# First mixer: the triangular solve cut into pieces, chunk Grams written compactly, and the two heads of a pair alternating on TensorE

## The chip, the core and the metric

The kernel runs on one core of one Trainium2 chip. The metric is the device time of one execution in microseconds (us); the time of a kernel is the median of its runs. Engine names are those of the profile: PE is TensorE, PEld its weight loads, DVE VectorE, ACT ScalarE, POOL GpSimd, SP SyncE. A number such as L1754 is a line of the kernel before.

## What is computed

Two blocks of layers follow each other: the first has two layers, the second one. Only the first layer's mixer (the first mixer) is changed. It runs an RWKV-7 recurrence over 528 tokens (16 learned ones and 512 of the sequence) for 8 heads of width 64:

```
def step(S, inp):
    r_t, w_t, k_t, v_t, kk_t, a_t = inp
    sa = jnp.einsum('bhvk,bhk->bhv', S, -kk_t)
    S = (S * w_t[:, :, None, :]
         + sa[..., None] * (kk_t * a_t)[:, :, None, :]
         + v_t[..., None] * k_t[:, :, None, :])
    o = jnp.einsum('bhvk,bhk->bhv', S, r_t)
    return S, o
```

The inputs r, k, v, the decay w and a come from one matrix product of the normalised input, h @ w_in, with each token mixed with the one before it; o is then normalised per head, gated, joined with a pooling branch and projected.

## The kernel before

**Chunked form.** The recurrence is run in chunks of 32 tokens (CH). Tokens lie in five blocks: block 0 holds the 16 learned tokens (META), blocks 1 to 4 hold 128 tokens, that is four chunks each. Within a chunk the tokens' mutual effect is a strictly lower triangular matrix per head, whose inverse (identity plus matrix) is wanted. All 32 pairs of a block and a head are solved at once, with one chunk on each quarter of the 128 partitions.

**The matrices.** On PE, `lab(i)` multiplies, for block i and each head, all 128 tokens with all 128 (L954); DVE's `lab_in` copies the four 32x32 squares on the diagonal out, masked (L2038). `Lab` is transposed in 32x32 squares (L2095), and `solve` runs over steps i = 1 to 30: at each, one product of 31 - i rows by i columns into `tmp` (L1754) and one addition of the same size (L1756), so the size rises from 30 elements to 240 and falls back to 30. The result is transposed into `Tc` (L2102). Block 0's small matrices are solved in the same way in 14 steps on POOL and land in `Tc0` (L2107).

**The order of work.** Every engine has its own program, written out by hand, and runs it in that order; waits are on semaphores. PE first makes the 18 output tiles of h @ w_in in groups L420; ACT evicts each, and DVE mixes it with its shifted self, `mix(k)`, two instructions (L2015, L2016). PE's `first_after` puts the small products between tiles. After the last tile PE waits for `kr`, which DVE tells once the last four mixes and POOL's products `kp2` (three for each of four tiles, L2358 to L2360) are done. Then PE makes four products for the gate and four for the bonus (L420, with `sml` and with `kks`).

**Pre-loop.** Block 0 goes through: `turn_tok` (transposes, L1004), `gram` (L1018; evicted and masked by DVE's `gram_in`, L2118 or L2123), `yy` (L1034), `u0` (L1062), `rkv` (L1103), `key_vals` (L1073), `beta_u` (L1083), `tu` (L1111); then block 1's four `gram`, its `yy`, `zz` (L1045, which needs `TB`, spread from `Tc` by POOL's `expand`, L2369) and `u0`.

**Loop.** For each of the 16 chunks of blocks 1 to 4, PE runs L1160 (state into the chunk), `key_vals`, `beta_u` and `state_out` (L1092), and in between the next block's `turn_tok`, `gram`, `yy`, `tu`, `zz`, `u0`. ACT and DVE evict the two halves of u (`u_in`), and DVE updates the state (`state`).

**Heads and pairs.** Four pairs p of two heads j fill the 128 partitions: head j has partitions 64j to 64j + 63. A float32 matmul stands in the trace as two rows, called passes here. In `lab` and `state_out` the inner loop is over j; in L1160, `gram`, `zz`, `key_vals` and `beta_u` it is over p or over the three products, so all of head group 0 comes before head group 1. L1160 and `gram` read the two heads from different input partitions; `zz`, `key_vals` and `beta_u` read the same input partitions and write different output partitions:

```
for j in range(2):
    for p in range(4):
        mm = pe.matmul(ps[64 * j:64 * j + 64, 2, p * 64:(p + 1) * 64], tok[rows, i % 2, 0, nat(p, j)],
                       Us[rows, 4 * j + p, :], start=False, stop=p == 3)
```

**Accumulators.** `acc_open` gives out three slots of two PSUM banks in turn, and waits until the slot's last user was evicted. `prep_bank` does the same for banks 0 and 1 (semaphores pb0, pb1).

## Time and profile before

| | us |
|---|---|
| runs shown | 3241.11, 3247.61, 3248.25 |
| median | 3247.61 |
| profiled execution | 3249.64 |
| its span | 3247.9 |
| PE busy in it | 2749.3 (85%) |
| DVE busy | 1516.6 (47%) |
| ACT busy | 936.3 (29%) |
| POOL busy | 83.2 (3%) |

The span runs from the first to the last recorded instruction; 1.7 us of the profiled execution lie around it. All times inside an execution are counted from the span's start. The first mixer's part after h @ w_in's last tile runs from about 174 to 428 us. Busy time says how long an engine had something in work, and a matmul's end is modelled; what a stage costs is read from the chain of waits and from who waited for whom. PEclk is the granted clock of TensorE as a share of its full 2.4 GHz; in a single stretch it is 1.00 or 0.50.

### The profile page before, as it was taken

Reading aid. Unit: us, or ns where it says so; the run is one execution under the profiler, and the core shown is the slowest. Engines: PE = TensorE matmul, PEld = TensorE weight load, DVE = VectorE, ACT = ScalarE, POOL = GpSimd, SP = SyncE. Lnnn points to the kernel's source line nnn. Section 1 sums busy time; section 2 is a strip of 40 time slices with the busy share of each in tenths; the row PEclk is TensorE's granted clock in tenths of the full one; section 3 lists DMA queues with packets and bytes.
Section 4 is the critical chain, followed back from the end, with each engine's and each line's share of the span. In section 5 each row is a group of like instructions: output and inputs, shape, how many; then the busy total and the mean of one; then the engine's idle time right before and its main releaser. Section 6 shows DMA issues by size and latency. Waiting matters only on the chain.

```text
span 3247.9 us, 38134 instructions
## 1 busy us (share of the span) xinstructions
PE 2749.3 (85%) x15692; PEld 1734.6 (53%) x15692; DVE 1516.6 (47%) x2253; ACT 936.3 (29%) x1487; POOL 83.2 (3%) x90
## 2 busy tenths in 40 slices
PE   6959987999889899679999797754776788889997
PEld 4748876888678555334444243532443336534443
DVE  4854327542363323436522463465444343467742
ACT  4212132222222322222222233212444124333321
POOL 0620000000000000000000000000000000000000
PEclk9967588999999555589999898766998899999999
DMA  3100010222212000012222121000001114012221
GB/s 129 66 0 27 27 53 27 105 105 104 78 39 100 26 0 1 0 52 75 96 100 97 49 104 67 1 0 14 1 28 52 38 67 156 27 52 104 96 89 62
DMA packets 27725, 187.97 MB, mean 58 GB/s; under 512 B 3072, under 2 KB 3584, under 8 KB 6048
## 3 DMA queue, kind: packets, MB, share of 16 engines
q1 hardware_dynamic: 27072, 183.75, 15.7%
q8 instruction: 124, 2.03, 0.3%
q10 hardware_dynamic: 480, 1.79, 0.2%
q14 instruction: 49, 0.40, 0.0%
HBM read 183.43 MB, written 2.10 MB: 57 GB/s over the span
## 4 chain that ended last, share of the span: by engine, by line
PE 72%; DVE 19%; ACT 5%; issue 2%; DMA 1%; DVEq 0%; ACTq 0%; SPq 0%
PE ps L423 35%; PE ps L420 19%; PE ps L1231 2%; DVE wk L517 2%; PE ps L1233 1%; ACT wsp L393 1%; DVE hn L373 1%; DVE wk L529 1%; PE ps L887 1%; DVE wsp L404 1%; DVE wk L1920 1%; PE ps L815 1%; PE ps L1230 1%; PE ps L1018 1%; DVE wk L1926 1%
## 5 line engine op out<-in xcount | busy, mean ns | idle before, releaser
L423 PE MATMUL ps<-hn,wsp 128*128 128x512 f16 x3120 | 687.6, 383 | 39.5 <-DVE hn L373 32.8
L404 DVE SCALAR_TENSOR_TENSOR wsp<-raw_w,wsp 128x2048 f16<-128x2048 f32 (+1 forms) x176 | 390.0, 2216 | 515.7 <-ACT wsp L393 510.8
L423 PEld LDWEIGHTS ps<-hn,wsp 128*128 128x128 f16 x3120 | 306.0, 99 | 422.6 <-issue 40.4
L423 PE MATMUL ps<-big,wsp 128*128 128x512 f16 (+2 forms) x2304 | 465.6, 364 | 16.8 <-issue 14.1
L420 PE MATMUL ps<-hn,wsp 128*128 128x264 f16 x3552 | 416.3, 280 | 32.2 <-DVE hn L373 32.1
L420 PEld LDWEIGHTS ps<-hn,wsp 128*128 128x128 f16 x3552 | 351.3, 99 | 96.5 <-issue 29.7
L393 ACT ACTIVATE wsp<-raw_w 128x2048 f16<-128x2048 f32 (+1 forms) x176 | 324.7, 1845 | 170.1 <-PE ps L420 68.3
L423 PEld LDWEIGHTS ps<-big,wsp 128*128 128x128 f16 (+1 forms) x2304 | 230.7, 100 | 246.6 <-issue 21.3
L420 PE MATMUL ps<-big,wsp 128*128 128x264 f16 x1920 | 218.1, 277 | 0.0
L420 PEld LDWEIGHTS ps<-big,wsp 128*128 128x128 f16 x1920 | 188.4, 98 | 29.5
L410 ACT ACTIVATE wk<-ps 128x512 f32<-128x512 f32 (+2 forms) x116 | 69.0, 595 | 401.9 <-PE ps L423 401.2
L423 PE MATMUL ps<-wk,cst 128*128 128x512 f32 (+1 forms) x154 | 99.0, 789 | 71.1 <-ACT wk L494 70.9
L410 ACT ACTIVATE big<-ps 128x528 f32<-128x528 f32 (+2 forms) x96 | 54.5, 567 | 344.0 <-PE ps L420 190.5
L1313 ACT ACTIVATE wk<-ps 128x528 f32<-128x528 f32 (+1 forms) x64 | 38.7, 604 | 265.4 <-PE ps L420 135.8
L2279 DVE TENSOR_REDUCE wk<-ps 128x1 f32<-128x144 f32 (+3 forms) x64 | 32.5, 508 | 174.2 <-PE ps L1233 174.1
L1763 DVE TENSOR_TENSOR wk<-wk 128x528 f32<-128x528 f32 (+1 forms) x64 | 44.8, 701 | 137.1 <-ACTq L224 135.0
L423 PEld LDWEIGHTS ps<-wk,cst 128*128 128x128 f32 x154 | 34.3, 254 | 133.4 <-issue 84.5
L887 PE MATMUL ps<-cst,wk 128*128 128x128 f32 x192 | 40.7, 310 | 73.2 <-DVE wk L1926 69.8
L420 PE MATMUL ps<-wk,cst 128*128 128x264 f32 x176 | 53.9, 464 | 44.4 <-ACT wk L494 44.4
L1775 DVE TENSOR_TENSOR h<-h,wk 128x512 f32<-128x512 f32 x24 | 16.6, 692 | 159.9 <-ACTq L224 159.6
L1231 PE MATMUL ps<-big 64*128 64x128 f32 (+3 forms) x128 | 90.0, 805 | 0.0
L1920 DVE TENSOR_REDUCE wk<-ps 128x1 f32<-128x128 f32 (+2 forms) x80 | 38.3, 478 | 96.4 <-PE ps L817 68.3
(330 smaller groups left out, 2993.9 us busy)
## 6 DMA issues: line engine op xcount, KB each, us to landing
raw_w<-slabs SPq DMA_DIRECT2D x166, 1024.0 KB, 5.5
raw_w<-slabs SPq DMA_DIRECT2D x8, 384.0 KB, 5.1
h<-xin SPq DMA_DIRECT2D x1, 2112.0 KB, 8.1
out<-hn SPq DMA_DIRECT2D x8, 256.0 KB, 2.8
big<-memx ACTq DMA_DIRECT2D x1, 1024.0 KB, 5.0
cst<-consts SPq DMA_DIRECT2D x1, 979.5 KB, 9.7
sml<-small SPq DMA_DIRECT2D x1, 768.0 KB, 11.5
wk<-ropes ACTq DMA_DIRECT2D x1, 528.0 KB, 3.6
```

What stands on the lines that cost most here:

```text
L393: L.fin(L.eng.activation(wsp[:, n % NW, 0, lo:hi], raw_w[:, q % 2, 0:hi - lo], ACT.Copy, scale=WSCALE), "hi")
L404: L.fin(L.eng.scalar_tensor_tensor(wsp[:, n % NW, 1, lo:hi], raw_w[:, q % 2, 0:hi - lo], WSCALE, wsp[:, n % NW, 0, lo:hi], ALU.mult, ALU.s ...
L410: return L.eng.activation(dst, src, ACT.Copy, scale=1.0 / WSCALE)
L420: m = L.eng.matmul(ps[:rows, b + z, 0:T0 // 2], lhsT, rhs[:, z * (T0 // 2):(z + 1) * (T0 // 2)], start=start, stop=stop)
L423: return L.eng.matmul(ps[:rows, b, 0:T], lhsT, rhs, start=start, stop=stop)
L517: L.step(L.eng.reciprocal(rs[:, 0:T], rs[:, 0:T]))
L887: mm = L.eng.transpose(ps[:, 6, b * P:(b + 1) * P], Pm[:, n % 2, b * P:(b + 1) * P], ident)
L1231: pe.matmul(ps[:, b + 1, 0:(i + 1) * P], q, qkv[c * 64:(c + 1) * 64, 8 + hd, META:META + (i + 1) * P], start=True, stop=False)
L1313: evac(L, cnt, T, lambda v: act.activation(halves(sq[:, m % 2, 0:T], T), v, ACT.Relu, scale=1.0 / WSCALE))
L1763: L.step(L.eng.tensor_tensor(sc[:, m % 2, 0:T], sq[:, m % 2, 0:T], sq[:, m % 2, 0:T], ALU.mult))
L1920: L.step(dve.tensor_reduce(stm[:, n % 2, 2:3], ps[:, b, 0:keys], AX, ALU.max))
L2279: L.step(dve.tensor_reduce(stt[:, n % 2, 4 + c:5 + c], flat[:, lo:hi], AX, ALU.max))
```

## The change

- `lab` becomes `lab_meta` and `lab_chunks`, both after tile 11: 128 matmuls of 32 by 32 instead of 32 of 128 by 128, written so that all squares lie in one slot in their final place. DVE takes them with two masked copies instead of 32, then transposes.
- Block 0's solve moves from POOL to DVE, between mix 12 and mix 13.
- The big solve is cut: steps 1 to 8 before the last four mixes; 9 to 13 and 14 to 18 around block 0's u eviction; the rest in four pieces behind block 1's four Gram evictions. Then comes the transpose into `Tc`.
- Since the solve's memory is still in use by then, block 0's Y and U have buffers of their own, and `zz(1)` comes before `yy(1)` on PE and ACT.
- The gate's products no longer wait for `kr`, only the bonus products do; ACT waits for `kp2` before it evicts the gate over data that POOL reads.
- In L1160, `gram`, `zz`, `key_vals` and `beta_u` the inner loop is over the two heads j.

```
-CONST = [("ident", 128), ("ones", 128), ("bsel", 2), ("bones", 128), ("gram", 384), ("own", 4),
+CONST = [("ident", 128), ("ones", 128), ("bsel", 2), ("bones", 128), ("gram", 384), ("own", 4), ("lmask", 32),
...
+    c["lmask"] = (i[:, None] % CH < np.arange(CH)[None]) * -1.0
...
         Tc = s_c(32, CH)
+        s_c.at = mid + 4400
         PC = s_c(4, NCH)
...
+        Ys0 = otmp[:, 0, :].rearrange("p (a b) -> p a b", a=8)
+        Us0 = sml[:, 0, :].rearrange("p (a b) -> p a b", a=8)
...
-            def lab(i):
...
+            def lab_meta():
+                L.take("ab")
+                b = acc_open(L, cnt, "lab0")
...
+                L.put(mm, "acc_full")
+            def lab_chunks():
+                b = acc_open(L, cnt, "lab")
+                for i in range(4):
+                    for p in range(4):
+                        for q in range(4):
+                            t = slice(META + P * i + CH * q, META + P * i + CH * q + CH)
+                            at = (4 * i + p) * CH
+                            for j in range(2):
+                                rows = slice(64 * j, 64 * j + 64)
+                                mm = pe.matmul(ps[CH * q:CH * q + CH, b + j, at:at + CH], Ba[rows, p, t], Aa[rows, p, t],
+                                               start=True, stop=True)
                 L.put(mm, "acc_full")
...
                 if k == 11:
-                    lab(1)
-                    lab(2)
-                if k == 12:
-                    lab(3)
-                    lab(4)
-                if k == 13:
-                    lab(0)
+                    lab_meta()
+                    lab_chunks()
             gemm_grid(L, cnt, 8, 18, n1, T0, src="hn", after=first_after)
-            L.take("kr")
             L.take("tgg")
             for j in range(4):
                 b = acc_open(L, cnt)
                 L.put(mm_T(L, b, sml[:, 1, j * P:(j + 1) * P], y(13), T0, True, True), "acc_full")
+            L.take("kr")
             for j in range(4):
...
-                    for j in range(2):
-                        rows = slice(64 * j, 64 * j + 64)
-                        t = slice(s, s + n)
-                        for z, (l, r) in enumerate(((Ba, Rk), (Kk, Aa), (Kk, Rk))):
+                    t = slice(s, s + n)
+                    for z, (l, r) in enumerate(((Ba, Rk), (Kk, Aa), (Kk, Rk))):
+                        for j in range(2):
+                            rows = slice(64 * j, 64 * j + 64)
                             mm = pe.matmul(ps[0:n, j, at + z * n:at + (z + 1) * n], l[rows, q, t], r[rows, q, t],
                                            start=True, stop=True)
                 L.put(mm, "rgr")
...
                 pe.wait_ge(sem("rtok"), 3 + 4 * i)
                 pe.wait_ge(sem("tb"), i)
                 prep_bank(k)
-                for j in range(2):
-                    for p in range(4):
+                for p in range(4):
+                    for j in range(2):
                         mm = pe.matmul(ps[64 * j:64 * j + 64, k, p * P:(p + 1) * P], tok[:, i % 2, 3, nat(p, j)],
                                        TB[:, 4 * j + p, :], start=True, stop=True)
                 L.put(mm, "rz")
...
                 n = BLOCKS[i][1]
                 pe.wait_ge(sem("ryd"), i + 1)
                 if i == 0:
-                    pe.wait_ge(sem("tc"), 1)
                     pe.wait_ge(sem("tc0"), 1)
...
-                for j in range(2):
-                    for p in range(4):
+                for p in range(4):
+                    for j in range(2):
                         pe.matmul(ps[64 * j:64 * j + 64, 2, p * 64:(p + 1) * 64], tok[rows, i % 2, 1, nat(p, j)],
                                   tok[rows, i % 2, 2, nat(p, j)], start=p == 0, stop=False)
...
-                for j in range(2):
-                    for p in range(4):
+                for p in range(4):
+                    for j in range(2):
                         mm = pe.matmul(ps[64 * j:64 * j + 64, 2, p * 64:(p + 1) * 64], tok[rows, i % 2, 0, nat(p, j)],
-                                       Us[rows, 4 * j + p, :], start=False, stop=p == 3)
+                                       (Us if i else Us0)[rows, 4 * j + p, :], start=False, stop=p == 3)
                 L.put(mm, "rS")
...
             turn_tok(1, 3, 0)
             for p in range(4):
                 gram(1, p)
+            zz(1, 1)
             yy(1, 0)
-            zz(1, 1)
             u0(1)
...
-                    for j in range(2):
-                        for p in range(4):
+                    for p in range(4):
+                        for j in range(2):
                             mm = pe.matmul(ps[CH * q:CH * q + w, 4 + j, p * 64:(p + 1) * 64],
                                            Zb[64 * j:64 * j + 64, i % 2, p, CH * q:CH * q + w],
                                            St[64 * j:64 * j + 64, c % 2, p, :], start=False, stop=p == 3)
-                        L.put(mm, f"ru{j}")
+                            if p == 3:
+                                L.put(mm, f"ru{j}")
                     key_vals(i, c, q, w)
...
+            act.wait_ge(sem("kp2"), 4)
             for j in range(4):
                 evac(L, cnt, T0, lambda v: act.copy(halves(Xt[0][:, j, :], T0), v))
...
             tok_in(1, 3, 0)
+            z_in(1, 1)
             y_in(1, 0)
-            z_in(1, 1)
...
-        def solve(L, T, Lm, tmp, n, rows):
+        def solve(L, T, Lm, tmp, n, rows, at=1, to=CH):
             eng = L.eng
-            L.step(eng.tensor_copy(T[0:rows], Lm[0:rows]))
-            flat = T[0:rows].rearrange("p a b -> p (a b)")
-            L.step(eng.memset(flat[:, 0:(n - 1) * CH + n:CH + 1], 1.0))
-            for i in range(1, n - 1):
+            if at == 1:
+                L.step(eng.tensor_copy(T[0:rows], Lm[0:rows]))
+                flat = T[0:rows].rearrange("p a b -> p (a b)")
+                L.step(eng.memset(flat[:, 0:(n - 1) * CH + n:CH + 1], 1.0))
+            for i in range(at, min(to, n - 1)):
...
+            def lab_in():
+                b, free = acc_named(L, "lab")
+                v = ps[:, b:b + 2, :].rearrange("p z (a c) -> p z a c", a=16)
+                m = C("lmask").unsqueeze(1).to_broadcast([P, 16, CH])
+                L.step(tt(Lab[:, 0:16, :], v[:, 0], m, ALU.mult))
+                L.fin(tt(Lab[:, 16:32, :], v[:, 1], m, ALU.mult), free)
...
             L.step(dve.memset(Lab0[0:32, :, :], 0.0))
-            lab_in(1)
-            lab_in(2)
+            lab_in_meta()
+            L.step(dve.transpose(Lt0[0:32, :, :], Lab0[0:32, :, :].rearrange("p u t -> p t u")))
+            lab_in()
+            L.step(dve.transpose(Lt, Lab.rearrange("p u t -> p t u")))
             mix(12)
-            lab_in(3)
-            lab_in(4)
+            solve(L, Tt0, Lt0, tmpT0, META, 32)
+            L.fin(dve.transpose(Tc0[0:32].rearrange("p u t -> p t u"), Tt0[0:32]), "tc0")
             mix(13)
-            lab_in(0)
-            L.step(dve.transpose(Lt0[0:32, :, :], Lab0[0:32, :, :].rearrange("p u t -> p t u")))
-            L.tell("kraw")
-            L.step(dve.transpose(Lt, Lab.rearrange("p u t -> p t u")))
-            solve(L, Tt, Lt, tmpT, CH, P)
+            solve(L, Tt, Lt, tmpT, CH, P, 1, 9)
             for k in range(14, 18):
                 mix(k)
             L.take("kp2", 4)
             L.tell("kr")
             L.step(dve.tensor_copy(PC, E[:, :, CH - 1::CH]))
-            L.fin(dve.transpose(Tc.rearrange("p u t -> p t u"), Tt), "tc")
             for j in range(4):
                 b, free = acc_named(L, f"bon{j}")
                 L.fin(tt(halves(Xt[1][:, j, :], T0), bank(b, T0), halves(y(8 + j), T0), ALU.mult), free)
-            L.take("s0")
...
             gram_in(0, 0)
+            solve(L, Tt, Lt, tmpT, CH, P, 9, 14)
             u_in(0, 0, META)
+            solve(L, Tt, Lt, tmpT, CH, P, 14, 19)
             state(0)
             for p in range(4):
                 gram_in(1, p)
+                solve(L, Tt, Lt, tmpT, CH, P, 19 + 3 * p, 22 + 3 * p)
+            L.fin(dve.transpose(Tc.rearrange("p u t -> p t u"), Tt), "tc")
...
-            pool.wait_ge(sem("kraw"), 3)
-            solve(L, Tt0, Lt0, tmpT0, META, 32)
-            L.tell("s0")
             pool.wait_ge(sem("kraw"), 2)
...
-                    u = 8 * (i - 1) + 4 * a
+                    u = 16 * a + 4 * (i - 1)
```

The other hunks put the new buffers in and cut `lab_in` to two functions. The rows below are the programs of the engines in order; the change's own line numbers are higher by 3 to 16.

**VectorE at the last four mixes.** Before, the end of the solve (L1754 product, L1756 addition) and the mixes (L2015, L2016):

```order
L1754 TENSOR_TENSOR wk<-wk 128x58
L1756 TENSOR_TENSOR wk<-wk 128x2x29
L1754 TENSOR_TENSOR wk<-wk 128x30
L1756 TENSOR_TENSOR wk<-wk 128x30
L2015 TENSOR_TENSOR wk<-big 128x528
L2016 SCALAR_TENSOR_TENSOR big<-wk,par,big 128x528
```

Now the same place (L1767 and L1769 are the solve, L2028 and L2029 the mix):

```order
L1767 TENSOR_TENSOR wk<-wk 128x184
L1769 TENSOR_TENSOR wk<-wk 128x23x8
L2028 TENSOR_TENSOR wk<-big 128x528
L2029 SCALAR_TENSOR_TENSOR big<-wk,par,big 128x528
L2028 TENSOR_TENSOR wk<-big 128x528
L2029 SCALAR_TENSOR_TENSOR big<-wk,par,big 128x528
```

The mixes stood behind step 30 (30 elements) and now stand behind step 8 (184 elements).

**VectorE at block 1's Gram evictions.** Before (L2145 the state of block 0, L2123 the twelve masked evictions, L2155 the next block's work):

```order
L2145 TENSOR_TENSOR wk<-ps,wk 128x256
L2123 TENSOR_TENSOR wk<-ps,cst 128x2x128 x12
L2155 TENSOR_REDUCE wk<-ps 16x4 x2
L2156 TENSOR_SCALAR wk<-wk 16x8
L2158 TENSOR_TENSOR otmp<-ps,wk 16x4x64 x2
```

Now (L2147 the state, L2125 the evictions of one pair):

```order
L2147 TENSOR_TENSOR wk<-ps,wk 128x256
L2125 TENSOR_TENSOR wk<-ps,cst 128x2x128 x3
L1767 TENSOR_TENSOR wk<-wk 128x228
L1769 TENSOR_TENSOR wk<-wk 128x12x19
L1767 TENSOR_TENSOR wk<-wk 128x220
L1769 TENSOR_TENSOR wk<-wk 128x11x20
L1767 TENSOR_TENSOR wk<-wk 128x210
L1769 TENSOR_TENSOR wk<-wk 128x10x21
L2125 TENSOR_TENSOR wk<-ps,cst 128x2x128 x3
```

Three steps of the solve stand behind each pair's eviction; the transpose into `Tc` (L2212) follows the last.

**TensorE before the loop,** with the semaphores waited for. Before (L1018 the last Gram, L1034 `yy`, L1045 `zz`, L1062 `u0`):

```order
L1018 MATMUL ps<-big 128x128 [waits pb1,pb0]
L1018 MATMUL ps<-wk,big 128x128
L1018 MATMUL ps<-big 128x128 x2
L1018 MATMUL ps<-wk,big 128x128
L1018 MATMUL ps<-big 128x128
L1034 MATMUL ps<-hn,wk 128x64 [waits pb0,rtok,rgm]
L1034 MATMUL ps<-hn,wk 128x64 x7
L1045 MATMUL ps<-big,hn 64x128 [waits pb1,tb,rtok]
L1045 MATMUL ps<-big,hn 64x128 x7
L1062 MATMUL ps<-wk,big 128x64 [waits ryd]
```

Now (L1029, L1056, L1045, L1072):

```order
L1029 MATMUL ps<-big 128x128 [waits pb1,pb0]
L1029 MATMUL ps<-big 128x128
L1029 MATMUL ps<-wk,big 128x128 x2
L1029 MATMUL ps<-big 128x128 x2
L1056 MATMUL ps<-big,hn 64x128 [waits pb1,tb,rtok]
L1056 MATMUL ps<-big,hn 64x128 x7
L1045 MATMUL ps<-hn,wk 128x64 [waits pb0,rtok,rgm]
L1045 MATMUL ps<-hn,wk 128x64 x7
L1072 MATMUL ps<-wk,big 128x64 [waits ryd]
```

`zz`, the one that waits for POOL's tb, has moved ahead of `yy`, and each of a Gram's three products is made for both heads before the next.

## Rows read from the trace of the kernel before

**Rows 1.** Busy time of the engines in three stretches of the first mixer's second half.

```profile
core 0: us, PE busy (x) PEld busy (x) DVE busy (x) ACT busy (x) POOL busy (x), PEclk, DMA share, GB/s
208.45:251.67 43.22, 32.71 (x269) 28.69 (x270) 9.97 (x26) 6.25 (x11) 0.00 (x0) 0.61 0.00 1
251.67:295.49 43.82, 41.26 (x405) 37.51 (x406) 18.99 (x38) 8.83 (x18) 2.11 (x2) 0.69 0.14 49
388.08:427.92 39.84, 33.31 (x314) 27.87 (x314) 15.61 (x32) 8.37 (x17) 0.00 (x0) 0.63 0.00 1
```

**Rows 2.** Waits between 174 and 210 us: total, times, longest (us).

```profile
PE ps L420 <- DVEq L224: 24.7, 1, 24.7
```

**Rows 3.** Timeline of VectorE, 155 to 232 us: start, duration, instruction.

```profile
156.05 1.96 DVE L2095 STREAM_TRANSPOSE wk<-wk 128x1024 f32<-128x1024 f32 x1
158.04 0.69 DVE L1748 COPY wk<-wk 128x1024 f32<-128x1024 f32 x1
...
167.68 1.22 DVE L1756 TENSOR_TENSOR wk<-wk 128x228 f32<-128x228 f32 x1
...
183.64 0.40 DVE L1756 TENSOR_TENSOR wk<-wk 128x234 f32<-128x234 f32 x1
...
192.40 0.71 DVE L2015 TENSOR_TENSOR wk<-big 128x528 f32<-128x528 f32 x1
...
197.78 0.77 DVE L2016 SCALAR_TENSOR_TENSOR big<-wk,par,big 128x528 f32<-128x528 f32 x1
...
230.07 1.34 DVE L2123 TENSOR_TENSOR wk<-ps,cst 128x256 f32<-128x256 f32 x3 [5.41 <-PE ps L1018]
```

**Rows 4.** Timeline of GpSimd, 60 to 400 us.

```profile
167.52 1.11 POOL L2358 TENSOR_TENSOR wk<-wk,big 128x528 f32<-128x528 f32 x1 [0.24 <-POOL wk L1756]
...
182.18 1.17 POOL L2360 TENSOR_TENSOR big<-big 128x528 f32<-128x528 f32 x1
204.88 2.19 POOL L2369 TENSOR_TENSOR big<-wk,cst 128x512 f32<-128x512 f32 x2 [21.53 <-ACTq L224]
```

**Rows 5.** Timeline of TensorE, 119 to 204 us.

```profile
132.15 2.06 PE L954 MATMUL ps<-wk,big 64*128 64x128 f32 x32
...
143.91 2.08 PE L954 MATMUL ps<-wk,big 64*128 64x128 f32 x16 [1.41 <-DVE wk L2038]
...
152.27 21.77 PE L420 MATMUL ps<-hn,wsp 128*128 128x264 f16 x192
...
203.82 3.72 PE L420 MATMUL ps<-wk,cst 128*128 128x264 f32 x16
```

**Rows 6.** Chain of waits, 296 to 325 us: start, length, what.

```profile
315.29 0.99 PE ps L1092 x16
316.28 2.17 PE ps L1018 x12
318.45 1.42 PE ps L1160 x16
319.87 1.52 PE ps L1073 x16
```

**Rows 7.** Matmuls of L1073 in progress during two tenths of a microsecond.

```profile
320.06:320.16 0.10, 0.10 (x3) 0.50 0.00 0
320.49:320.59 0.10, 0.10 (x6) 0.50 0.00 0
```

**Rows 8.** Groups of TensorE, 251.67 to 427.9 us: busy us, mean ns of one.

```profile
L1083 PE MATMUL ps<-wk,hn 32*64 32x64 f32 x256 | 21.0, 275 | 0.7 <-DVE wk L2134 0.7
L1160 PE MATMUL ps<-wk,sml 64*32 64x64 f32 x256 | 19.4, 269 | 0.0
L1073 PE MATMUL ps<-hn 32*64 32x64 f32 x256 | 19.2, 258 | 0.0
...
L1034 PE MATMUL ps<-hn,wk 128*128 128x64 f32 x48 | 11.0, 424 | 0.0
L1062 PE MATMUL ps<-wk,big 128*128 128x64 f32 x48 | 9.6, 384 | 0.0
L1045 PE MATMUL ps<-big,hn 128*64 128x128 f32 x48 | 8.6, 428 | 0.0
```

More of the change, by code:

```diff
@@ L943, in key_back @@
                     L.put(mm, "acc_full")
-            def lab(i):
-                if i == 1:
-                    L.take("ab")
-                s, n = BLOCKS[i]
-                b = acc_open(L, cnt, f"lab{i}")
+            def lab_meta():
+                L.take("ab")
+                b = acc_open(L, cnt, "lab0")
                 for p in range(4):
@@ L953, in lab @@
                         rows = slice(64 * j, 64 * j + 64)
-                        mm = pe.matmul(ps[0:n, b + j, p * P:p * P + n], Ba[rows, p, s:s + n], Aa[rows, p, s:s + n],
+                        mm = pe.matmul(ps[0:META, b + j, p * P:p * P + META], Ba[rows, p, 0:META], Aa[rows, p, 0:META],
                                        start=True, stop=True)
+                L.put(mm, "acc_full")
[10 more added lines that the diff above has]
+                                               start=True, stop=True)
                 L.put(mm, "acc_full")
@@ L1061, in u0 @@
                         lhsT = Tc0[0:n, 4 * j + p, 0:n] if i == 0 else TB[:, 4 * j + p, :]
-                        mm = pe.matmul(ps[0:n, 4 + j, p * 64:(p + 1) * 64], lhsT, Ys[0:n, 4 * j + p, :],
+                        mm = pe.matmul(ps[0:n, 4 + j, p * 64:(p + 1) * 64], lhsT, (Ys if i else Ys0)[0:n, 4 * j + p, :],
                                        start=p == 0, stop=i == 0 and p == 3)
@@ L1111, in tu @@
                         mm = pe.matmul(ps[0:n, 3 + 3 * j, p * 64:(p + 1) * 64], RBm[0:n, i % 2, 4 * j + p, 0:n],
-                                       Us[0:n, 4 * j + p, :], start=False, stop=p == 3)
+                                       (Us if i else Us0)[0:n, 4 * j + p, :], start=False, stop=p == 3)
                 L.put(mm, "ro")
@@ L1572, in y_in @@
                 L.take("ry")
-                L.fin(act.copy(Ys[0:n, :, :], ps[0:n, k, :].rearrange("p (a b) -> p a b", a=8)), "ryd")
+                L.fin(act.copy((Ys if i else Ys0)[0:n, :, :], ps[0:n, k, :].rearrange("p (a b) -> p a b", a=8)), "ryd")
                 L.tell(f"pb{k}")
@@ L1585, in u_in @@
                 L.take("u0" if i == 0 else "ru0")
-                L.fin(act.copy(Us[rows, 0:4, :], ps[rows, 4, 0:256].rearrange("p (a b) -> p a b", a=4)), "rua")
+                L.fin(act.copy((Us if i else Us0)[rows, 0:4, :], ps[rows, 4, 0:256].rearrange("p (a b) -> p a b", a=4)), "rua")
             def o_square(i):
@@ L2020, in key_scaled, with lab_in_meta @@
                 L.fin(ts(Aa[:, j, :], y(4 + j), V("ev_k_k", j), None, ALU.mult), "kkd")
-            def lab_in(i):
-                n = BLOCKS[i][1]
-                b, free = acc_named(L, f"lab{i}")
+            def lab_in_meta():
+                b, free = acc_named(L, "lab0")
                 v = ps[:, b:b + 2, :].rearrange("p z (a c) -> p z a c", a=4)
-                m = C("gram")[:, P:2 * P]
-                if i == 0:
-                    o = Lab0[0:META, 0:8, :].rearrange("p (z a) t -> p z a t", z=2)
-                    for z in range(2):
-                        ins = tt(o[:, z], v[0:META, z, :, 0:META],
-                                 m[0:META, 0:META].unsqueeze(1).to_broadcast([META, 4, META]), ALU.mult)
-                        L.fin(ins, free) if z else L.step(ins)
-                    return
-                for q in range(4):
-                    R = slice(CH * q, CH * q + CH)
-                    for z in range(2):
-                        ins = tt(Lab[R, 8 * (i - 1) + 4 * z:8 * (i - 1) + 4 * z + 4, :], v[R, z, :, CH * q:CH * q + CH],
-                                 m[R, CH * q:CH * q + CH].unsqueeze(1).to_broadcast([CH, 4, CH]), ALU.mult)
-                        if q == 3 and z:
-                            L.fin(ins, free)
-                        else:
-                            L.step(ins)
+                m = C("lmask")[0:META, 0:META].unsqueeze(1).to_broadcast([META, 4, META])
+                o = Lab0[0:META, 0:8, :].rearrange("p (z a) t -> p z a t", z=2)
+                L.step(tt(o[:, 0], v[0:META, 0, :, 0:META], m, ALU.mult))
+                L.fin(tt(o[:, 1], v[0:META, 1, :, 0:META], m, ALU.mult), free)
+            def lab_in():
[4 more added lines that the diff above has]
+                L.fin(tt(Lab[:, 16:32, :], v[:, 1], m, ALU.mult), free)
             mix(0)
@@ L2105, in _ @@
                 L.fin(tt(halves(Xt[1][:, j, :], T0), bank(b, T0), halves(y(8 + j), T0), ALU.mult), free)
-            L.take("s0")
-            L.fin(dve.transpose(Tc0[0:32].rearrange("p u t -> p t u"), Tt0[0:32]), "tc0")
             def gram_in(i, p):
@@ L2133, in u_in @@
                 L.take("u0" if i == 0 else "ru1")
-                L.fin(dve.tensor_copy(Us[rows, 4:8, :],
+                L.fin(dve.tensor_copy((Us if i else Us0)[rows, 4:8, :],
                                       ps[rows, 5, 0:256].rearrange("p (a b) -> p a b", a=4)), "rud")
```

## The prediction

> **What bounds the kernel now.** I read the windows first, then who waited for whom, then the timelines around the longest wait, last the chain. In the two measured blocks of the loop PE is busy 41.3 of 43.8 us and 33.3 of 39.8 us, at a mean granted clock of 0.69 and 0.63 [rows 1]; DVE and ACT are busy less than half of either. The loop is bound by PE, and by how quickly one matmul follows another. Ahead of it stands one large hole: after its last tile (152.27 + 21.77 = 174.0) PE waits 24.7 us for DVE, until 198.7 [rows 2, 5]. DVE spends these on the solve, which lasts until 192.40, and on four mixes, done at 197.78 + 0.77 = 198.55 [rows 3]. Only then come the gate's four products and, at 203.82, the bonus products [rows 5]. Neither solve is needed that early. Between the two lies the pre-loop, 208.45 to 251.67, with PE busy 32.7 of 43.2 us [rows 1].
>
> **A. The hole: bonus products at 180.1 instead of 203.8 (-23.7 us).**
> - Before the tiles end: PE's first Gram products for the solve stood at 132.15 (2.06 us for two blocks at that clock) and 143.91 (2.08 us for one) [rows 5], with waits for DVE between. Now 136 small matmuls, each in two passes, stand at 132.15 after tile 11. Their price is in no row; by the nearest group that alternates heads, 16 passes in 0.99 us [rows 6], 272 passes take 17 us at 1.20 GHz and half that if the engine is at full clock, as it was for the group at 132.15. These pass 32 columns each, L1092 passes 64, so half of either is the lower end. I take 6 us, between 4.5 and 9, so that the tiles go on at 138.5. Six tiles at 21.77 / 4 = 5.44 each then end at 171.1, and the gate's products, which wait for nothing any more, at 176.2. On DVE sixteen copies a time become two; those, the two transposes (1.96 and less) and the memset are done before tile 12 arrives.
> - DVE from tile 12 (evicted about 144.7): mix 12 (1.5), the small solve of 28 operations of at most 56 elements, put at 0.25 since 234 elements took 0.40, with 0.6 for its copy (0.69 for the large one [rows 3]) and 1.0 for its transpose (together 8.6), mix 13 (1.5), the large solve's copy (0.7 [rows 3]) and ones: 157.3. Then steps 1 to 8, 16 products and additions.
> - POOL's twelve `kp2` products (167.52 to 183.35, 15.8 us [rows 4]) need the last key tile, about 156.4, since POOL has no small solve ahead of them any more. So they again lie beside DVE's solve and end at 172.2. Beside them an addition of 228 elements took 1.22 us, after them one of 234 took 0.40 [rows 3, 4]. 12 of the 16 operations at a pitch of 1.25 and four at 0.4 reach 173.8; four mixes (192.40 to 198.55, 6.2) reach **kr at 180.0**. Without any stretching the last mix would wait for tile 17 and the gate's products would end last, 176.2; with all 16 and some mixes stretched, 185. I keep -27.6 and -18.8 as ends. ACT's new wait for `kp2` (172.2) ends before the first gate product is ready, so it costs nothing; if POOL were over 4 us late, the gate's evictions, the bonus products behind them in the three slots and all that follows would be late with it.
>
> **B. The pre-loop: 43.2 to 47.7 us (+4.5).** The rest of the solve lies here now. Steps 19 to 30 take 184.08 to 192.40, 8.3 us [rows 3], and stand between four evictions of three products, 1.34 each [rows 3] (for each pair 1.34, then 2.5 to 1.5 of solve). Then the transpose into `Tc` (1.96), and POOL's expansion, 2.19 for two [rows 4]. From the first eviction to `tb`: 5.4 + 8.3 + 2.0 + 2.2 = 17.9. Behind it on PE stand `zz`, `yy`, `u0` of block 1, a third of 8.6, 11.0 and 9.6 each [rows 8], that is 9.1 in sum with `zz` alternating: 27.0 from the first eviction to the loop, where it was 251.67 - 230.07 = 21.6. Steps 9 to 18 (20 operations at 0.44, 8.8) are ahead of that eviction; DVE waited 5.41 just before it [rows 3] and was busy only 10.0 of the 43.2 us [rows 1], so the cover is there, but up to 3.4 might show. Block 0's own alternating groups give some 1.5 back. I take -0.9 for the two, so 43.2 + 5.4 - 0.9 = 47.7; ends +2 (PE at full clock behind `tb`) and +9 (the steps show, PE at half clock).
>
> **C. The loop: 176.3 to 155.2 us (-21).** L1092, which alternates the heads, takes 0.99 for its 16 passes, L1160, which doesn't, 1.42, in one chain at the same clock [rows 6]: ratio 0.70. For `gram`: 16 alternating passes of `lab` took 2.08 at half clock [rows 5], so 12 would take 1.56, against 2.17 [rows 6]: 0.72. Applied to the loop's busy times [rows 8]: L1160 19.4, -5.8; L1073 19.2, -5.8; L1083 21.0, -6.3; `zz` 8.6, -2.4; twelve `gram` at some 1.9 (2.17 at half clock, 1.64 at the loop's mean), -6.4. Sum -26.7. PE's idle share (2.6 us in the first block, 6.5 in the last [rows 1]) shows that DVE, ACT or POOL end the wait in places; there a shorter product only lengthens the wait. I take off 5.5 for that: **-21**. Ends: -12, if the products that write different output rows gain nothing (first rival), -27 if nothing is hidden.
>
> The rest: the constants grow by 32 x 128 x 4 bytes, 16 KB, 0.3 us at the start by the 49 GB/s of a block [rows 1], and at most that. No other transfer is added; the DMA share in the loop is at most 0.14 [rows 1], so I expect no late weights from 40 us saved.
>
> **Sum.** -23.7 + 4.5 - 21 = -40.2 from the profiled execution's 3249.6: 3209.4. The median of the runs is 2.0 us below that execution, so I state **3207**. About 0.2%, 6.5 us, is what a measurement of this kernel can tell from no change.
>
> **The rivals.**
> 1. *Only groups whose heads read different input partitions gain* (L1160, `gram`). `key_vals`, `beta_u` and `zz` then keep their 14.5, 11.5 of it after hiding: 3219. Against it: while L1073 passes from head group 0 to 1, with the same input partitions and other output columns, 6 matmuls are in progress instead of 3 [rows 7]. For it: no group of the trace alternates in output columns alone. Chance 0.12. The Trainium skill, "TensorE: Matmul & The Clock Gate", Part 3, "What overlaps and what doesn't", says that a weight load overlaps matmuls in flight only where the row groups differ. By that rule this rival holds, and rows 7 speak against it.
> 2. *The loop is granted more clock.* Its mean is 0.66; the stretches differ by 0.06 without a change in the work [rows 1]. At 0.76 the loop would take 155.2 x 0.66 / 0.76 = 134.8: 3187. For it: that spread. Against it: PE was already busy 94% in a block at 0.69. Chance 0.18.
> 3. *The loop is granted less,* as the same passes take less time: at 0.58, 176.6 us, nothing gained in C: 3228. Chance 0.07. A kr at 185 alone would give 3212 and is inside my range.
> 4. *Slower: alternating output columns serialise.* If each pass of L1073 and L1083 waited for the one before, a group of 16 would take 16 x 0.27 = 4.4 [rows 8] instead of 0.84 (0.70 of 19.2 / 16): 32 groups, +114 us, 3321. It decides from a group of 2.1 us upward (0.84 + 40.2 / 32). The overlap in rows 7 speaks against it. Chance 0.03.
>
> That the change does nothing of what it says I exclude: the hole is a single wait, and what it waits for has moved.
>
> **Range and chances.** My forecast has 0.60; with its own ends, not all on one side at once, it runs from 3196 to 3219. The range, 3184 to 3228, takes in the first three rivals at their values and leaves out the fourth, the tails of the second and third and of the unknown clock, some 0.2. Faster 0.95; slower 0.04 (the fourth rival and a clock that falls further with kr late); 0.01 lies between.
>
> **What would show it.** Right: PE's wait ahead of the bonus products is 1 to 9 us, not 24.7; DVE's solve operations are 1.2 to 1.4 only beside POOL's; DVE is in solve pieces between Gram evictions and PE waits some 5 us for `tb`; L1160 has 1.0 and 0.6 per group at the two clocks, L1073 and L1083 1.06 and 0.6, `gram` 1.56 and 0.8; the loop is 150 to 160 us. Wrong in A if the last mix ends after 185; in B if the loop starts over 52 us after the bonus products' end; in C if L1073 stays at 1.5 at half clock, or if the mean granted clock leaves 0.60 to 0.72.

## The result, and the profile after

The changed kernel takes 3234.43 us (median of 14 runs, 3222.63 to 3248.89) where the kernel before takes 3246.97 in the same comparison: a ratio of 0.9966, interval 0.9954 to 0.9978. It is faster, by 0.34%, and not by the 1.2% forecast; 3207 was predicted, and the range ended at 3228. All lines below are of the changed kernel (L1170 is L1160 of before, L1083 `key_vals`, which was L1073, L1093 `beta_u`, which was L1083, L1029 `gram`, L1045 `yy`, L1056 `zz`, L1072 `u0`); where a run adds lines, its own numbers are up to 14 higher.

The windows of the profile come first: from the bonus products to block 0, from there to the loop, and the loop; they answer to [rows 1].

```profile
core 0: us, PE busy (x) PEld busy (x) DVE busy (x) ACT busy (x) POOL busy (x), PEclk, DMA share, GB/s
181.85:189.42 7.57, 6.65 (x17) 4.96 (x18) 3.05 (x5) 0.00 (x0) 0.00 (x0) 0.62 0.00 0
189.42:239.86 50.44, 31.50 (x268) 27.10 (x268) 26.46 (x70) 6.26 (x11) 2.10 (x2) 0.55 0.00 1
239.86:413.18 173.32, 159.12 (x1526) 139.15 (x1526) 70.90 (x144) 37.64 (x71) 6.33 (x6) 0.53 0.07 25
```

In the kernel before, the loop up to the same instruction, the first product behind it, was

```profile
251.67:427.71 176.04, 162.56 (x1525) 145.53 (x1525) 70.92 (x144) 37.61 (x71) 6.32 (x6) 0.65 0.07 25
```

The table compares the two profiled executions (3249.6 and 3238.9 us).

| part, us | before | predicted change | after | measured change |
|---|---|---|---|---|
| start to the bonus products | 203.8 | -23.7 | 181.85 | -22.0 |
| bonus products to block 0's turn | 4.6 | 0 | 7.6 | +2.9 |
| pre-loop | 43.2 | +4.5 | 50.4 | +7.2 |
| loop | 176.0 | -21 | 173.3 | -2.7 |
| from there to the end | 2820.2 | 0 | 2823.9 | +3.7 |
| span | 3247.9 | -40.2 | 3237.1 | -10.8 |

The solve's part came out nearly as forecast. The loop did not, and it makes up 18.3 of the 29.4 us that are missing. Its granted clock is 0.53, against 0.65 before (the prediction put that at 0.66), and it stays at 0.50 from 194.5 us to 341. From run to run, too, the time goes with the clock: the fastest of the 14 runs (3222.6 us) has a mean of 0.862 over the whole program, the slowest (3248.9) 0.852. TensorE's timeline (start, duration, instruction, the wait before it) shows that the groups themselves do nearly what was forecast at either level:

```profile
181.85 6.65 PE L421 MATMUL ps<-wk,cst 128*128 128x264 f32 x16 [5.02 <-DVEq L225]
...
230.00 1.98 PE L1056 MATMUL ps<-big,hn 128*64 128x128 f32 x16 [7.93 <-POOLq L225]
231.90 3.68 PE L1045 MATMUL ps<-hn,wk 128*128 128x64 f32 x16
236.25 3.68 PE L1072 MATMUL ps<-wk,big 128*128 128x64 f32 x16 [0.68 <-ACT wk L1585]
239.86 1.07 PE L1170 MATMUL ps<-wk,sml 64*32 64x64 f32 x16
240.86 1.12 PE L1083 MATMUL ps<-hn 32*64 32x64 f32 x16
...
345.09 0.64 PE L1170 MATMUL ps<-wk,sml 64*32 64x64 f32 x16
345.66 0.68 PE L1083 MATMUL ps<-hn 32*64 32x64 f32 x16
```

The wait ahead of the bonus products is 5.0 us, not 24.7 [rows 2]; L1170 takes 1.07 and 0.64 where 1.0 and 0.6 were expected, L1083 1.12 and 0.68 (1.06 and 0.6), a Gram of one pair 1.66 and 0.94 (1.56 and 0.8). A new wait of 7.9 us stands ahead of `zz`, and the products on both sides of it run at the lower level. VectorE's timeline shows who makes it:

```profile
163.63 1.36 DVE L1769 TENSOR_TENSOR wk<-wk 128x84 f32<-128x84 f32 x1
...
174.41 0.33 DVE L1769 TENSOR_TENSOR wk<-wk 128x168 f32<-128x168 f32 x1
...
180.94 0.77 DVE L2029 SCALAR_TENSOR_TENSOR big<-wk,par,big 128x528 f32<-128x528 f32 x1
...
184.09 0.71 DVE L2109 TENSOR_TENSOR big<-ps,big 128x528 f32<-128x528 f32 x1 [1.99 <-PE ps L421]
...
193.03 1.44 DVE L2120 TENSOR_TENSOR wk<-ps,cst 16x64 f32<-16x64 f32 x6 [3.71 <-PE ps L1029]
...
210.57 1.34 DVE L2125 TENSOR_TENSOR wk<-ps,cst 128x256 f32<-128x256 f32 x3 [4.81 <-PE ps L1029]
...
225.62 1.91 DVE L2212 STREAM_TRANSPOSE wk<-wk 128x1024 f32<-128x1024 f32 x1
```

and GpSimd's the two ends of what it does in that time:

```profile
158.73 1.12 POOL L2361 TENSOR_TENSOR wk<-wk,big 128x528 f32<-128x528 f32 x1 [18.72 <-ACT wk L1565]
...
173.07 1.12 POOL L2363 TENSOR_TENSOR big<-big 128x528 f32<-128x528 f32 x1
227.66 2.18 POOL L2372 TENSOR_TENSOR big<-wk,cst 128x512 f32<-128x512 f32 x2 [53.48 <-DVE wk L2212]
```

The stretched solve operations lie beside GpSimd's products, and the stretching ends with them (1.36 at 163.63, 0.33 at 174.41), as in [rows 3, 4]; the last mix ends at 181.7. VectorE is idle for 2.0, 3.7 and 4.8 us ahead of the bonus, of block 0's and of block 1's first Gram, and then has the last twelve steps behind the Grams, so that the transpose into `Tc` comes at 225.6 and the expansion ends at 229.8.

### The profile page after: what moved, and what is told of

Its sections match the earlier page's. It is cut to its first block, busy times and chain, and to the rows that moved or that the text cites. A ratio compares the mean times of both kernels' runs of the same rounds, so it can differ in the third digit from the quotient of the medians.

```text
span 3237.1 us, 38487 instructions
## 1 busy us (share of the span) xinstructions
PE 2749.6 (85%) x15884; PEld 1729.6 (53%) x15884; DVE 1513.8 (47%) x2253; ACT 936.8 (29%) x1487; POOL 73.1 (2%) x60
## 4 chain that ended last, share of the span: by engine, by line
PE 73%; DVE 19%; ACT 4%; issue 3%; DMA 1%; DVEq 0%; ACTq 0%; POOL 0%; SPq 0%; POOLq 0%
PE ps L424 35%; PE ps L421 19%; PE ps L1242 2%; DVE wk L518 2%; PE ps L1244 1%; DVE hn L374 1%; DVE wk L530 1%; ACT wsp L394 1%; PE ps L891 1%; PE ps L819 1%; DVE wk L1933 1%; PE ps L1241 1%; DVE wsp L405 1%; DVE hn L373 1%; DVE wk L1939 1%
## 5 line engine op out<-in xcount | busy, mean ns | idle before, releaser
L424 PE MATMUL ps<-big,wsp 128*128 128x512 f16 (+2 forms) x2304 | 464.8, 364 | 16.5 <-issue 13.7
L421 PEld LDWEIGHTS ps<-hn,wsp 128*128 128x128 f16 x3552 | 352.8, 100 | 97.5 <-issue 29.4
L394 ACT ACTIVATE wsp<-raw_w 128x2048 f16<-128x2048 f32 (+1 forms) x176 | 324.7, 1845 | 170.5 <-PE ps L421 68.3
L421 PE MATMUL ps<-wk,cst 128*128 128x264 f32 x176 | 56.8, 483 | 49.4 <-ACT wk L495 44.3
```

The costliest lines, as they stand in the source:

```text
L394: L.fin(L.eng.activation(wsp[:, n % NW, 0, lo:hi], raw_w[:, q % 2, 0:hi - lo], ACT.Copy, scale=WSCALE), "hi")
L421: m = L.eng.matmul(ps[:rows, b + z, 0:T0 // 2], lhsT, rhs[:, z * (T0 // 2):(z + 1) * (T0 // 2)], start=start, stop=stop)
L424: return L.eng.matmul(ps[:rows, b, 0:T], lhsT, rhs, start=start, stop=stop)
```

## Experiments

Two theories for the lost clock: **alternation** costs it (theory 1), or TensorE's **waits** ahead of the loop do (theory 2). One table holds all runs; "ahead" is the pre-loop, and loop and clock come from the windows of one profile of each. The runs were made in five sets, each with its own runs of the kernel before, whose median lay between 3242.7 and 3247.0 us. So kernels of different sets are compared by their ratios; a difference of their medians can be off by some 4 us.

| kernel | median us | ratio to before (95% interval) | ahead | loop | clock in it |
|---|---|---|---|---|---|
| changed | 3234.4 | 0.9966 (0.9954 to 0.9978) | 50.4 | 173.3 | 0.53 |
| no_alternation | 3242.1 | 0.9985 (0.9976 to 0.9995) | 50.9 | 176.0 | 0.65 |
| only_alternation | 3241.9 | 0.9974 (0.9962 to 0.9987) | 41.9 | 171.0 | 0.55 |
| keep_waits | 3234.2 | 0.9957 (0.9940 to 0.9973) | 50.5 | 173.5 | 0.53 |
| keep_loop | 3203.0 | 0.9864 (0.9849 to 0.9879) | 50.4 | 141.8 | 0.85 |
| keep_loop_old_order | 3254.1 | 1.0046 (1.0024 to 1.0069) | 50.9 | 189.8 | 0.68 |
| zz_old_order | 3216.4 | 0.9919 (0.9896 to 0.9941) | 51.3 | 151.9 | 0.67 |
| solve_spread | 3234.9 | 0.9968 (0.9952 to 0.9984) | 42.7 | 170.5 | 0.55 |
| keep_loop_before | 3246.8 | 1.0008 (0.9999 to 1.0017) | 44.4 | 176.9 | 0.75 |
| only_zz | 3258.7 | 1.0055 (1.0035 to 1.0074) | 44.1 | 188.2 | 0.58 |
| spread_zz_old | 3220.7 | 0.9933 (0.9910 to 0.9956) | 43.6 | 156.0 | 0.64 |
| spread_keep | 3198.7 | 0.9864 (0.9844 to 0.9883) | 43.6 | 145.8 | 0.84 |
| spread_keep_mixes | 3196.6 | 0.9866 (0.9842 to 0.9890) | 44.3 | 145.8 | 0.84 |
| zz_twice | 3222.2 | 0.9934 (0.9910 to 0.9959) | 49.8 | 153.8 | 0.67 |
| zz_then_wide | 3218.3 | 0.9912 (0.9883 to 0.9941) | 49.6 | 153.0 | 0.67 |

**The change in two halves.** `no_alternation` is the changed kernel with the five hunks that swap the loops over p and j undone; `only_alternation` is the kernel before with these five hunks alone.

> The changed kernel with the heads in the old order in the Gram products, L1170, the key values, beta times u and zz; the solve stays cut and the gate early. Theory 1, alternation itself costs the clock (the same passes packed closer are followed by the lower level): the loop goes back to a mean granted clock of about 0.66 and some 176 us, so the time is that of the changed kernel within 6 us, 3229 to 3241. Theory 2, the waits of TensorE ahead of the loop cost the clock, and the loop goes on at the level it begins with: the clock stays near 0.53, the old order costs about 33 us there, 3260 to 3270.

> The kernel before with the heads alternating in the five groups, nothing else. Theory 1 (alternation costs the clock): the loop's groups take 1.06 and 0.64 us but the granted clock falls to about 0.53, the loop is 173 us and the time 3240 to 3248. Theory 2 (the waits ahead of the loop cost it): the clock stays at about 0.66, the loop takes 150 to 155 us and the time is 3218 to 3228.

The windows of their loops, the first with the old order:

```profile
237.86:413.86 176.00, 162.64 (x1525) 145.85 (x1525) 70.92 (x144) 37.65 (x71) 6.33 (x6) 0.65 0.07 25
```

and the second with the new one and the old solve:

```profile
253.93:424.90 170.97, 155.60 (x1525) 136.21 (x1525) 70.94 (x144) 37.61 (x71) 6.32 (x6) 0.55 0.07 26
```

Theory 1 holds: the clock goes with the order of the heads, not with the solve. TensorE's waits ahead of the loop of `no_alternation` are nearly those of the changed kernel (5.0 us for `kr`, 7.7 ahead of `zz`, against 5.0 and 7.9), and still the clock is 0.65, so theory 2 falls. The median of the first is one microsecond above its range. Each half is worth 4.6 to 4.8 us by the medians, 0.15% and 0.26% by the ratios.

**Filled waits, and wide products in the loop.** `keep(n)` makes n products that nobody reads:

```
+            def keep(n):
+                for _ in range(n):
+                    pe.matmul(ps[:, 7, 0:512], ident.bitcast(F16)[:, 0:P], C("gram").bitcast(F16)[:, 0:512],
+                              start=True, stop=True)
```

`keep_waits` puts `keep(12)` ahead of the wait for `kr` and `keep(6 if p < 3 else 18)` behind the four `gram(1, p)`; `keep_loop` puts `keep(1)` ahead of and behind `key_vals`, ahead of and behind `state_out`.

> The changed kernel with matrix products that nobody reads (128 x 128 by 512 columns, fp16, into a free bank) in TensorE's waits: 12 ahead of the wait for kr, 6 behind each of the first three Grams of block 1, 18 behind the fourth. Theory 2 (the waits cost the clock): zz, yy and u0 of block 1 at the full clock, 5 us less, and a loop at 0.66 or more, 155 us: 3205 to 3215. Theory 1 (alternation costs it): only the 5 us ahead of the loop, 3227 to 3232. If the products themselves delay the rest and raise nothing: 3240 or more.

> The changed kernel with one such product that nobody reads behind L1170, the key values, beta times u and the state's output of every chunk, 64 in all. If the loop's small products are why the lower level is granted, and these wide ones bring the higher one back: 64 times 0.21 us added, the loop at a clock of 0.9 or more, 125 to 140 us: 3190 to 3205. If the clock stays near 0.53: 64 times 0.43 us added less what falls into waits, 3250 to 3262.

`keep_waits` in windows, the pre-loop and the loop, then its `zz` in the timeline:

```profile
186.00:236.50 50.50, 39.53 (x304) 29.27 (x305) 26.45 (x70) 6.25 (x11) 2.11 (x2) 0.68 0.00 1
236.50:409.95 173.45, 158.79 (x1526) 138.80 (x1525) 70.94 (x144) 37.61 (x71) 6.32 (x6) 0.53 0.07 25
```

```profile
226.64 1.97 PE L1063 MATMUL ps<-big,hn 128*64 128x128 f32 x16 [4.65 <-issue]
```

The clock ahead of the loop rose from 0.55 to 0.68, but the 18 products ended 4.65 us too early, `zz` began at half clock again, the pre-loop was as long as ever, and the loop kept 0.53. Since part of the wait was left, this run alone would not have decided against theory 2. Not even the 5 us came, and the time is 2 us above that case: VectorE's steps bound the stretch, as `solve_spread` shows below. `keep_loop` mostly holds the clock (0.85, where 0.9 was expected), and the loop loses 31.5 us with 64 products more in it:

```profile
237.42:379.25 141.83, 127.74 (x1589) 99.09 (x1589) 71.65 (x144) 37.61 (x71) 6.32 (x6) 0.85 0.09 31
```

**The same wide products with the old order, and in the kernel before.**

> The changed kernel with the 64 unread wide products in the loop, and the five groups in the old order of heads: against the same kernel with alternating heads (3203.0) it shows what alternation is worth where the clock is held. If the gain per group is as forecast: about 14 us in the sixteen chunks (0.96, 0.96, 0.88 against 0.68, 0.68, 0.64 at full clock, less what waits hide) and some 6 in Grams and zz, so 3217 to 3225. If alternation is worth nothing even then: 3200 to 3206.

> The kernel before with the same 64 unread wide products in its loop. Against the changed kernel with them (3203.0) it shows what the whole change is worth where the clock is held. If the change's parts are worth what was forecast at equal clock (solve and pre-loop about 17, alternation about 20): 3237 to 3243. If the wide products alone give what the change with them gave: 3212 to 3220.

The loops of the two:

```profile
239.22:429.03 189.81, 178.17 (x1589) 146.52 (x1589) 70.93 (x144) 37.64 (x71) 6.33 (x6) 0.68 0.07 23
```

```profile
253.41:430.29 176.88, 165.07 (x1590) 136.21 (x1589) 70.94 (x144) 37.65 (x71) 6.33 (x6) 0.75 0.07 25
```

Both expectations missed. In the changed kernel with the old order the wide products made the loop 13.8 us longer than without them (189.8 against 176.0 of `no_alternation`), at a clock of 0.68; in the kernel before they gave nothing (0.75, 176.9 us). So their value depends on the order of the groups between them; why, these runs do not show.

**`zz` alone.** Shown is the edit of `zz_old_order`; `only_zz` makes the reverse edit in the kernel before.

```
-                for p in range(4):
-                    for j in range(2):
+                for j in range(2):
+                    for p in range(4):
                         mm = pe.matmul(ps[64 * j:64 * j + 64, k, p * P:(p + 1) * P], tok[:, i % 2, 3, nat(p, j)],
```

> The changed kernel with only zz in the old order of heads. Its two rises of the clock in the kernel before fell into zz or just ahead of it. If zz's longer stretch is what brought the clock back: the loop's mean granted clock is 0.6 or more, the loop 155 to 165 us and the time 3220 to 3228. If it is all the alternating groups together: the clock stays at 0.53 to 0.56, zz costs 0.9 us more four times, 3234 to 3240.

> The kernel before with nothing changed but the heads of zz alternating. If alternating zz alone takes the full clock from the loop (in the runs so far a rise stands within 6 us behind the end of an old-order zz in most cases, and behind no alternating one that began at half clock): the loop's mean clock falls from 0.65 to 0.52 to 0.57, the loop from 176 to 195 to 210 us, the time 3258 to 3280, slower than before. If zz costs the clock only together with the other groups: the clock stays at 0.65, zz saves 2 us, 3240 to 3246.

Windows of `zz_old_order`: the loop, block 2's `zz`, and the 17 us that begin 1.3 us behind it:

```profile
239.26:391.15 151.89, 135.29 (x1526) 118.65 (x1526) 70.95 (x144) 37.65 (x71) 6.33 (x6) 0.67 0.08 29
277.51:280.39 2.88, 2.88 (x18) 2.55 (x17) 1.87 (x5) 0.00 (x0) 0.00 (x0) 0.50 1.01 404
281.70:298.80 17.10, 14.11 (x247) 12.26 (x246) 6.35 (x15) 6.15 (x13) 2.11 (x2) 1.00 0.01 3
```

The same place in the changed kernel, `zz` and the 17 us behind it:

```profile
279.29:281.27 1.98, 1.98 (x18) 1.65 (x17) 1.74 (x5) 0.00 (x0) 0.00 (x0) 0.50 1.02 414
281.27:298.36 17.09, 17.09 (x146) 15.33 (x146) 2.67 (x7) 3.73 (x7) 2.11 (x2) 0.50 0.08 31
```

The kernel before, block 2's `zz` and 17 us behind it:

```profile
290.39:293.27 2.88, 2.88 (x18) 2.55 (x17) 1.87 (x5) 0.00 (x0) 0.00 (x0) 0.50 0.94 364
293.90:310.90 17.00, 15.42 (x222) 13.76 (x222) 5.97 (x14) 5.65 (x12) 2.11 (x2) 1.00 0.01 4
```

And the loop of `only_zz`:

```profile
251.66:439.81 188.15, 176.09 (x1526) 157.46 (x1526) 70.93 (x144) 37.64 (x71) 6.33 (x6) 0.58 0.07 23
```

This is the cause of the lost clock; `zz_old_order` even came out 4 us below its range, and `only_zz` lost less of its loop than expected (188 us, not 195 to 210). A `zz` that is 0.9 us faster loses the full clock for the next 17 us: put back, it gives 18 us by the medians, 15 by the ratios; alternated in the kernel before, it makes that kernel slower by 0.55%. Over all profiles but the two of the next part, the clock rose between 0.6 us ahead of the end of an old-order `zz` and 1.6 us behind it in 18 of 26 cases that began at half clock, and in none of 23 cases of an alternating one. In the kernel before it did so at blocks 1 and 2; at blocks 3 and 4 it rose only 15 to 16 us behind, so an old-order `zz` does not always bring the rise.

**Length or order?** `zz_twice` runs the alternating passes over `[0, 1, 2, 3, 0, 1, 2, 3]`; `zz_then_wide` has `keep(4)` behind each `zz`.

> The changed kernel with zz's sixteen alternating passes made twice, the second time over the same outputs, some 2 us of TensorE more for each of the four blocks. If what brings the clock back is how long TensorE works on zz with all 128 input partitions, whatever the order: the loop at 0.62 or more, 155 to 162 us, 3217 to 3228. If it is that the heads are in the old order: the clock stays at 0.52 to 0.56, 6 to 8 us are added, 3238 to 3246.

> The changed kernel with four unread wide products (128 x 128 by 512 columns) right behind each zz, sixteen in all, 0.43 us each at half clock. If more work of full width at this place is enough to bring the clock back: the loop at 0.62 or more, 152 to 160 us, 3213 to 3226. If only the old order of zz does it: the clock stays at 0.52 to 0.56, 5 to 7 us added, 3236 to 3244.

The loops of the two, `zz_twice` first:

```profile
236.44:390.28 153.84, 137.15 (x1573) 120.39 (x1573) 70.90 (x144) 37.65 (x71) 6.33 (x6) 0.67 0.08 29
```

```profile
236.26:389.24 152.98, 135.62 (x1537) 116.41 (x1537) 70.92 (x144) 37.62 (x71) 6.32 (x6) 0.67 0.09 29
```

The old order is not needed. With more work at this place, useful or not, the clock rose at all 8 of these `zz`, between 0.1 us ahead of their end and 2.9 us behind it, and the loop took 20 us less than the changed kernel's although 1.6 to 1.9 us were added to each block. That the old order brings the rise by its greater length alone fits this, but is not shown: no run gave the alternating `zz` just the 0.9 us that it lacks.

**The solve's steps moved forward.** `solve_spread` uses VectorE's idle time that the timeline above shows:

```
             L.step(dve.tensor_copy(PC, E[:, :, CH - 1::CH]))
+            solve(L, Tt, Lt, tmpT, CH, P, 9, 11)
...
+                if j < 2:
+                    solve(L, Tt, Lt, tmpT, CH, P, 11 + j, 12 + j)
+            solve(L, Tt, Lt, tmpT, CH, P, 13, 17)
...
-            solve(L, Tt, Lt, tmpT, CH, P, 9, 14)
+            solve(L, Tt, Lt, tmpT, CH, P, 17, 22)
             u_in(0, 0, META)
-            solve(L, Tt, Lt, tmpT, CH, P, 14, 19)
+            solve(L, Tt, Lt, tmpT, CH, P, 22, 27)
             state(0)
+            solve(L, Tt, Lt, tmpT, CH, P, 27, 31)
+            L.fin(dve.transpose(Tc.rearrange("p u t -> p t u"), Tt), "tc")
             for p in range(4):
                 gram_in(1, p)
-                solve(L, Tt, Lt, tmpT, CH, P, 19 + 3 * p, 22 + 3 * p)
-            L.fin(dve.transpose(Tc.rearrange("p u t -> p t u"), Tt), "tc")
```

> The changed kernel with the solve's steps 9 to 30 moved forward into the idle time that VectorE has between the bonus products and block 1's first Gram (2.0, 1.05, 1.05, 3.7 and 4.8 us idle there), so that none is left behind the Gram evictions. If the stretch ahead of the loop is bound by VectorE's steps and the expansion behind them, as the filled waits suggest: 50.4 becomes 42 to 45 us, and the time 3225 to 3230. If the steps delay the bonus or block 0 instead: 48 to 52 us, 3232 to 3238.

The pre-loop became 7.8 us shorter, as forecast, but the time stayed at 3234.9 us, where 3225 to 3230 was expected:

```profile
188.37:231.03 42.66, 31.49 (x268) 27.09 (x269) 23.24 (x62) 6.26 (x11) 2.11 (x2) 0.56 0.00 1
...
1970.90:2209.20 238.30, 147.12 (x525) 95.27 (x523) 115.97 (x198) 50.36 (x107) 0.00 (x0) 0.63 0.03 10
```

The second line is a stretch of a later layer, which the change does not touch. The changed kernel does the same work in

```profile
1980.00:2210.00 230.00, 138.79 (x526) 88.51 (x523) 115.98 (x198) 50.36 (x107) 0.00 (x0) 0.65 0.03 10
```

so 8 us go in a place where VectorE's and ScalarE's busy times agree to 0.01 us, while TensorE was busy 8.3 us longer at a lower mean clock. At the first mixer's end this profile was 11.7 us ahead of the changed kernel's, at the program's end 2.1.

**Together.** `spread_zz_old` is `solve_spread` with `zz` in the old order. `spread_keep` is `solve_spread` with the wide products of `keep_loop`, `keep(8)` behind `out_turn` in chunk 2, and `zz` of block 1 in the old order. `spread_keep_mixes` also has

```
-            solve(L, Tt, Lt, tmpT, CH, P, 1, 9)
-            for k in range(14, 18):
+            solve(L, Tt, Lt, tmpT, CH, P, 1, 4)
+            mix(14)
+            solve(L, Tt, Lt, tmpT, CH, P, 4, 5)
+            for k in range(15, 18):
...
```

and has the later steps moved back to match (5 to 13 behind `kr`, the rest around block 0's work).

> The changed kernel with the solve's steps moved forward, as in the run before, and zz in the old order. If the two gains add (7.7 ahead of the loop; 18 from zz): 3205 to 3213. If the clock of the later program takes the gain of the moved steps back, as it did with the steps alone: 3213 to 3220.

> The changed kernel with the steps moved forward, the 64 unread wide products in the loop, eight more where TensorE waits behind the turn of the output (2.1 us idle there, and the clock fell each time), and zz of block 1 alone in the old order. If all add to the 3203.0 of the wide products alone: loop at a clock of 0.9 and 125 to 135 us, ahead of it 43, 3180 to 3193. If the eight more only lengthen the loop: 3194 to 3200.

> As the run before, and the last four mixes between the first five steps of the solve instead of behind step 8, steps 5 to 13 behind kr. TensorE's wait for kr (5.0 us) should fall to 0 to 1, the bonus products then stand at the full clock (3.7 instead of 6.4): 6 to 8 us less than the run before, 3174 to 3186. If the later steps delay block 0's state or the first Gram of block 1 by as much: the same as the run before within 3 us.

The first took the second of its cases, 0.7 us past it, and isn't below `zz_old_order`. In `spread_keep` the eight extra products, 24 over the whole loop, did not raise the clock (0.84 against 0.85 of `keep_loop`), and the loop is longer (145.8 against 141.8), as its second case had it. In the last, the wait for `kr` fell to 1.2 us and the bonus products ran at full clock; but VectorE now stood in the moved steps, and block 0's turn waited for its last bonus eviction:

```profile
177.58 2.94 PE L421 MATMUL ps<-wk,cst 128*128 128x264 f32 x12 [1.21 <-DVEq L225]
180.72 1.16 PE L421 MATMUL ps<-wk,cst 128*128 128x264 f32 x4 [0.20 <-DVE big L2123]
184.56 1.03 PE L1021 MATMUL ps<-cst,big 128*16 128x128 f32 x8 [2.69 <-DVE big L2123]
```

A gain over `spread_keep` is not shown, as the intervals overlap. Both are faster than either kernel of this case: 1.1 to 1.6% below the one before, and by the ratios 1.0% below the changed one.

## Why the prediction was wrong

**A, the hole (-23.7): right mechanism, 1.7 us short.** It measured -22.0. The sixteen operations of steps 1 to 8 took 16.5 us and the four mixes 6.2, as priced. But they began at 159.0, not 157.3, since tile 12 reached VectorE 2.4 us later than put (147.1, not 144.7) and the small solve gave only 0.7 of it back. What A left out is the clock: the 5.0 us of waiting for `kr` were followed by bonus products mostly at half clock, 6.65 instead of 3.72, the +2.9 of the table.

**B, the pre-loop (+4.5): right mechanism, too small.** It measured +7.2, inside its ends. First eviction to `tb` took 19.3 instead of 17.9, `zz`, `yy` and `u0` 9.9 instead of 9.1, since they ran at half clock throughout. Of steps 9 to 18, which it feared might show with up to 3.4 us, nothing showed: VectorE was still idle for 4.8 us just ahead of block 1's first eviction, and `solve_spread` shows that the idle time there holds all the steps.

**C, the loop (-21): the failed step.** The ratios were right: at 0.67, `zz_old_order` needs 151.9 us where 176.0 were needed at 0.65. Taken to one clock (an estimate, 176.0 x 0.65 / 0.67 = 170.7) the four other groups give 18.8; the forecast for these, 26.7 less 2.4 for `zz` less 5.5 hidden, is 18.8. That they agree to the tenth is luck: the 5.5 was a guess, and the estimate scales idle time too. What failed is "applied to the loop's busy times", which are times at the clock of before. `zz` was booked at -2.4; it measured +21.4 in the changed kernel (173.3 against 151.9) and +12.1 in the kernel before (188.2 against 176.0), because rises to the full clock stood at `zz` and no longer come there. C's own sign of being wrong, a mean granted clock outside 0.60 to 0.72, came with 0.53.

**The rivals.** The third, less clock, is what happened; it was given 0.07, priced at a clock of 0.58 where 0.53 came, and "the same passes take less time" was its reason; beside an old-order `zz` the other four groups cost no clock for it (0.67 against 0.65), while `zz` by itself brought the kernel before down to 0.58. The first fell: L1083, same input partitions, went from 1.52 in the chain [rows 6] to 1.12 in the timeline, at half clock. By the rule of the Trainium skill cited there ("TensorE: Matmul & The Clock Gate", Part 3, "What overlaps and what doesn't") it would have stayed; the measurement decides, and rows 7 pointed to it.

**From the loop to the end: forecast 0, measured +3.7.** In one stretch of a later layer two profiles differ by 8.3 us with a different clock, as shown above. That the shift of the earlier work decides this is a guess that no run here tests.

## What to carry to other kernels

Price a change on TensorE with the granted clock as a term of its own: look which work the rise to the full level stands behind in the trace, and treat shortening that work as a risk, even where each product gets faster. Alternate small products, but measure each group alone; here four gained some 19 us, by the estimate above, and the fifth took 21 back. Before a stage's gain is booked, compare the time from that stage's end to the end of the program too.
